# Encoder layer with sixteen experts: a third group of blocks by seven products, and the down chunks between the products

**Trace summary.** The page is one execution under the profiler, slowest core; times in us unless marked ns, Lnnn a source line. Parts: engine busy times, 40 slices in busy tenths (PEclk is TensorE's granted clock), DMA queues, the critical chain, the costliest instruction groups (busy, mean ns, idle before and its releaser), DMA issues.

```text
span 3050.5 us, 43187 instructions
## 1 busy us (share of the span) xinstructions
PE 2978.3 (98%) x15416; PEld 2518.6 (83%) x15416; DVE 2356.9 (77%) x2327; ACT 1686.0 (55%) x2045; POOL 725.3 (24%) x373
## 2 busy tenths in 40 slices
PE   8999999999959999999999999999999999999998
PEld 7998999988847888888888888888888888888886
DVE  6545999986674597887979779797877979778778
ACT  3225888861223465565656556565555656556566
POOL 2445241401130032130303203031230303204000
PEclk9999999999979999999999999999999999999999
DMA  6332011123354465755657566665855657566686
GB/s 221 109 123 65 12 32 32 36 74 128 117 192 160 152 221 177 264 180 208 192 192 248 182 227 198 215 205 179 270 173 208 201 193 237 187 236 193 209 290 246
DMA packets 371435, 532.68 MB, mean 175 GB/s; under 512 B 36624, under 2 KB 311824, under 8 KB 371344
## 3 DMA queue, kind: packets, MB, share of 16 engines
q1 hardware_dynamic: 356464, 488.47, 47.0%
q0 software_dynamic: 10656, 38.80, 4.7%
q10 hardware_dynamic: 4224, 4.19, 0.4%
HBM read 470.59 MB, written 60.82 MB: 174 GB/s over the span
## 4 chain that ended last, share of the span: by engine, by line
PE 85%; DVE 5%; issue 4%; POOLq 2%; POOL 1%; DVEq 1%; ACT 1%; DMA 0%; SPq 0%; ACTq 0%
PE ps_y L1200 22%; PE ps_gu L1142 16%; PE ps_gu L1132 11%; PE ps_y L1142 10%; PE ps_y L1132 6%; PE ps_o L1008 6%; PE ps_pv L947 3%; PE ps_t L935 3%; PE ps_x L1168 2%; PE ps_s L853 1%; PE ps_s L852 1%; DVE nmax L1834 1%; POOLq L2310 1%; PE ps_x L1122 1%; POOLq L2302 1%
## 5 line engine op out<-in xcount | busy, mean ns | idle before, releaser
L2020 DVE TENSOR_TENSOR w_l<-w_raw,w_h 128x2048 fp32r<-128x2048 f32 x464 | 1050.3, 2285 | 188.6 <-ACT w_h L1572 188.0
L1572 ACT ACTIVATE w_h<-w_raw 128x2048 fp32r<-128x2048 f32 x468 | 888.4, 1914 | 312.7 <-DVE w_raw L2027 140.6
L2411 POOL TENSOR_TENSOR idx_s<-idx_e,no_shift 128x2 uint32<-128x2 uint32 x15 | 71.4, 4761 | 1411.4 <-ACT xg L1607 1411.4
L1200 PE MATMUL ps_y<-w_h,hh 128*128 128x512 f32 x1008 | 319.3, 398 | 0.0
L1200 PE MATMUL ps_y<-w_l,hh 128*128 128x512 f32 x1008 | 311.8, 390 | 0.0
L1200 PE MATMUL ps_y<-w_h,hl 128*128 128x512 f32 x1008 | 311.1, 390 | 0.0
L1142 PE MATMUL ps_gu<-w_h,x_h 128*128 128x512 f32 x704 | 278.2, 395 | 0.0
L1142 PE MATMUL ps_gu<-w_h,x_l 128*128 128x512 f32 x704 | 274.6, 390 | 0.0
L1142 PE MATMUL ps_gu<-w_l,x_h 128*128 128x512 f32 x704 | 274.1, 389 | 0.0
L2027 DVE TENSOR_TENSOR w_raw<-w_raw 128x2048 f32<-128x2048 f32 x112 | 255.7, 2283 | 0.0
L2414 POOL DMA_INDIRECT acc_d<-xg,idx_s x30 | 247.3, 8242 | 17.2 <-issue 17.2
(11 more groups left out here) (365 smaller groups left out, 6512.9 us busy)
## 6 DMA issues: line engine op xcount, KB each, us to landing
w_raw<-in_w_gate SPq DMA_DIRECT2D x256, 512.0 KB, 4.5
w_raw<-in_w_up SPq DMA_DIRECT2D x256, 512.0 KB, 6.2
w_raw<-in_w_down SPq DMA_DIRECT2D x128, 1024.0 KB, 5.8
xin<-in_x SPq DMA_DIRECT2D x16, 512.0 KB, 5.7
xln_d<-xln SPq DMA_DIRECT2D x16, 512.0 KB, 5.6
res<-xln_d SPq DMA_DIRECT2D x16, 512.0 KB, 3.2
h_d<-hid SPq DMA_DIRECT2D x16, 512.0 KB, 2.6
acc_d<-acc SPq DMA_DIRECT2D x16, 512.0 KB, 2.6
```

Source lines behind the costliest of these rows:

```text
L1200: last = nc.tensor.matmul(ps_y[g][:, c2 * 512:(c2 + 1) * 512], a[:, k, tok], w[:, slot, kk * D + c2 * 512:kk * D + (c2 + 1) * 512], start= ...
L1572: nc.scalar.activation(w_h[:, SLOT_OF[kind][n], :], w_raw[:, HOME_OF[kind][c], :], ACT.Copy).then_inc(w_hi, 1)
L2020: nc.vector.tensor_tensor(w_l[:, slot, :], w_raw[:, home, :], w_h[:, slot, :].bitcast(f32), ALU.subtract).then_inc(w_lo, 1)
```

**Timings so far.**

- median of 3 runs: 3056.09 us (3054.78 to 3057.16)
- the profiled execution's own time: 3052.31 us
- its span in the profile: 3050.5 us
- TensorE matmul busy, of the span: 2978.3 us (98%)
- TensorE weight load busy: 2518.6 us (83%)
- VectorE busy: 2356.9 us (77%)
- ScalarE busy: 1686.0 us (55%)
- chain that ended last: TensorE's share: 85%

**Reference program.**

```python
def expert_choice_ffn(x, w_router, w_gate, w_up, w_down):
    ...
    gate, idx = lax.top_k(aff.T, cap)          # cap = 128 tokens of each group
    xe = jnp.take(tok, idx, axis=0)
    h = jax.nn.silu(jnp.einsum('ecd,edf->ecf', xe, w_gate)) * jnp.einsum('ecd,edf->ecf', xe, w_up)
    ye = jnp.einsum('ecf,efd->ecd', h, w_down) * gate[..., None].astype(x.dtype)
    out = jnp.zeros_like(tok).at[idx.reshape(-1)].add(ye.reshape(-1, D))
```

**Patch.** Experts 1 to 14 get three quads in place of two: six blocks go by seven products and two (the four chunks n0 to n3 in the first quad) plainly, 29 products in all. The high and low parts made are 33 for 30, and the weight sums twelve for eight. The down chunks D0 to D4 move between the products of the second and third quad. The four rounds of the next expert's tokens, which came after the third to sixth down chunk, now come after all hidden blocks are split, with half a down chunk after each. In the first quad TensorE takes n0 before t1.0, while the list of parts has t1.0 before n0. `down_part` is the body of `down` for one or both halves of a chunk.

```diff
-        SEVEN_OPS = ("b11", "b21", "t1", "n0", "t2", "n1", "t3", "n2", "b22", "t4", "n3")
-        SEVEN_HOME = {"b11": 0, "b12": 1, "b21": 2, "b22": 3, "n0": 4, "n1": 5, "n2": 6, "n3": 7,
-                      "t1": 1, "t2": 1, "t3": 0, "t4": 2}
-        SEVEN_LOADS = ((2, 0), (1, 0), (2, 1), (1, 1), (0, 0), (0, 1), (3, 0), (3, 1))
-        SEVEN_BLOCK = (1, 2, 0, 3)
-        SEVEN_FREE = (6, 8, 9, 8, 3, 5, 7, 10)
-        SEVEN_HOMES = (0, 1, 2, 3, 4, 5, 4, 5, 0, 4, 1, 3, 2, 5, 2, 5, 2, 4, 0, 1, 2, 3, 4, 5)
-        SEVEN_DONE = (1, 2, 3, 4, 5, 7, 8, 9, 10, 11, 13)
+        SEVEN_OPS = ("b11.0", "b21.0", "t1.0", "n0", "t2.0", "n1", "t3.0", "n2", "b22.0", "t4.0", "n3",
+                     "b21.1", "t1.1", "D0", "b11.1", "t2.1", "D1", "t3.1", "b21.2", "b22.1", "t4.1",
+                     "t1.2", "D2", "b11.2", "t2.2", "D3", "t3.2", "D4", "b22.2", "t4.2", "D5", "D6", "D7")
+        SEVEN_LOADS = ("b12.0", "b22.0", "b21.0", "b11.0", "n0", "n1", "n2", "n3", "b21.1", "b12.1", "b11.1", "b22.1",
+                       "D0", "D1", "b21.2", "b12.2", "b11.2", "b22.2", "D2", "D3", "D4", "D5", "D6", "D7")
+        SEVEN_HOMES = (1, 0, 2, 3, 4, 5, 4, 5, 3, 4, 1, 0, 2, 5, 2, 4, 5, 1, 0, 3, 0, 3, 4, 5)
+        SEVEN_FREE = (8, 8, 9, 6, 3, 5, 7, 10, 20, 16, 17, 19, 13, 16, 29, 25, 26, 28, 22, 25, 27, 30, 31, 32)
+        SEVEN_GU = {"b11.0": 1, "b21.0": 2, "n0": 3, "t1.0": 4, "t2.0": 5, "n1": 7, "t3.0": 8, "n2": 9, "b22.0": 10,
+                    "t4.0": 11, "n3": 13, "b21.1": 14, "t1.1": 15, "b11.1": 16, "t2.1": 17, "t3.1": 18, "b21.2": 19,
+                    "b22.1": 20, "t4.1": 21, "t1.2": 22, "b11.2": 23, "t2.2": 24, "t3.2": 25, "b22.2": 26, "t4.2": 27}
+        SUM_HOME = {"t1": "b12", "t2": "b12", "t3": "b11", "t4": "b21"}
+        F_OF = (1, 0, 2, 3, 4, 5, 6, 7)
+        QUADS = 3
+        GU_SEVEN = SEVEN_GU["t4.2"]
...
+            def first_quad(e):
+                written(e, 0)
+                product(CHAIN, quad(0, 0), *ready(e, "b11.0"), True, True)
+                product(SECOND, quad(1, 0), *ready(e, "b21.0"), True, True)
+                pe.wait_ge(y_ready, GROUPS * e - 1)
+                plain_block(e, "n0", 0, 0, False)
+                plain_block(e, "n0", 0, 1, True)
+                pe.wait_ge(s_split, 2 * e)
+                product(OTHER, mixed(0), *ready(e, "t1.0"), True, True)
+                copied(e, 0, 1)
+                added(e, 0, 1)
+                product(CHAIN, mixed(1), *ready(e, "t2.0"), False, True)
+                plain_block(e, "n1", 1, 0, True)
+                plain_block(e, "n1", 1, 1, True)
+                copied(e, 0, 2)
+                product(CHAIN, mixed(3), *ready(e, "t3.0"), False, True)
+                hidden_transposes(e, 0)
+                written(e, 2)
+                plain_block(e, "n2", 0, 0, False)
+                plain_block(e, "n2", 0, 1, True)
+                added(e, 0, 2)
+                product(OTHER, mixed(2), *ready(e, "b22.0"), False, True)
+                copied(e, 0, 3)
+                product(CHAIN, quad(1, 1), *ready(e, "t4.0"), False, True)
+                plain_block(e, "n3", 1, 0, True)
+                hidden_transposes(e, 1)
+                plain_block(e, "n3", 1, 1, True)
+
+            def second_quad(e):
+                product(SECOND, quad(1, 0), *ready(e, "b21.1"), True, True)
+                hidden_transposes(e, 2)
+                added(e, 0, 3)
+                product(OTHER, mixed(0), *ready(e, "t1.1"), True, True)
+                written(e, 8)
+                pe.wait_ge(y_ready, GROUPS * e)
+                down_part(e, SEVEN, 0, (0,))
+                product(CHAIN, quad(0, 0), *ready(e, "b11.1"), True, True)
+                down_part(e, SEVEN, 0, (1,))
+                copied(e, 1, 1)
+                product(CHAIN, mixed(1), *ready(e, "t2.1"), False, True)
+                hidden_transposes(e, 3)
+                down(e, SEVEN, 1)
+                copied(e, 1, 2)
+                product(CHAIN, mixed(3), *ready(e, "t3.1"), False, True)
+                added(e, 1, 1)
+                product(SECOND, quad(1, 0), *ready(e, "b21.2"), True, True)
+                added(e, 1, 2)
+                product(OTHER, mixed(2), *ready(e, "b22.1"), False, True)
+                copied(e, 1, 3)
+                product(CHAIN, quad(1, 1), *ready(e, "t4.1"), False, True)
+
+            def third_quad(e):
+                added(e, 1, 3)
+                product(OTHER, mixed(0), *ready(e, "t1.2"), True, True)
+                down_part(e, SEVEN, 2, (0,))
+                written(e, 12)
+                product(CHAIN, quad(0, 0), *ready(e, "b11.2"), True, True)
+                down_part(e, SEVEN, 2, (1,))
+                copied(e, 2, 1)
+                product(CHAIN, mixed(1), *ready(e, "t2.2"), False, True)
+                hidden_transposes(e, 4)
+                down(e, SEVEN, 3)
+                hidden_transposes(e, 5)
+                copied(e, 2, 2)
+                product(CHAIN, mixed(3), *ready(e, "t3.2"), False, True)
+                down_part(e, SEVEN, 4, (0,))
+                added(e, 2, 2)
+                product(OTHER, mixed(2), *ready(e, "b22.2"), False, True)
+                copied(e, 2, 3)
+                down_part(e, SEVEN, 4, (1,))
+                product(CHAIN, quad(1, 1), *ready(e, "t4.2"), False, True)
...
             def stage_e7(e):
                 pe.wait_ge(x_lo, XR * (e + 1))
-                for q in range(QUADS):
-                    seven_products(e, q)
-                pe.wait_ge(hf_ready, GROUPS * FBLK * e + (2 * FBLK - 2))
-                for m in range(KF // 2):
-                    down(e, SEVEN, m)
-                    if m < 2:
-                        hidden_transposes(e, FBLK - 2 + m)
-                    if 2 <= m < 2 + XR:
-                        x_round(e + 1, m - 2, False)
+                first_quad(e)
+                second_quad(e)
+                third_quad(e)
+                hidden_transposes(e, 6)
+                down(e, SEVEN, 5)
+                hidden_transposes(e, 7)
+                pe.wait_ge(h_split, FBLK * e + FBLK)
+                x_round(e + 1, 0, False)
+                for n in range(1, XR):
+                    down_part(e, SEVEN, 6 + (n - 1) // 2, ((n - 1) % 2,))
+                    x_round(e + 1, n, False)
+                down_part(e, SEVEN, 7, (1,))
 
             expert_steps(pe, stage_e, stage_e7)
...
+                for n in range(XR):
+                    x_hi_copy(e + 1, n, False, after == SEVEN)
+                    if n < 2:
+                        w_hi_copy(after, e + 1, n)
+                if after == SEVEN:
+                    mixed_hi(e)
+                w_hi_copy(after, e + 1, 2)
                 y_out(e, False)
+                w_hi_copy(after, e + 1, 3)
 
             expert_steps(act, stage_e, stage_e7)
...
+                lo("t2.0")
+                add_part(0, 0, 1, SEVEN_GU["b21.0"], SECOND)
+                sum_3(e, 0)
+                lo("n1")
+                lo("t3.0")
+                lo("n2")
+                sum_4(e, 0)
+                lo("b22.0")
+                hidden_free(e, 0)
+                for g in range(GROUPS):
+                    hidden(e, g, hf[:, 0, g, :], PLAIN[g][:, FB:2 * FB], False)
+                lo("t4.0")
+                add_part(0, 2, 3, SEVEN_GU["t3.0"], OTHER)
+                hidden_lo(e, 0)
+                lo("n3")
+                hidden_free(e, 1)
+                hidden(e, 2, hf[:, 1, 1, :], partial[:, 2, FB:2 * FB], True)
+                lo("b21.1")
+                add_part(0, 1, 2, SEVEN_GU["b22.0"], OTHER)
+                hidden(e, 3, hf[:, 1, 0, :], partial[:, 1, FB:2 * FB], True)
+                sum_1(e, 1)
+                lo("t1.1")
+                hidden_free(e, 2)
+                hidden(e, 4, hf[:, 0, 0, :], partial[:, 0, FB:2 * FB], False)
+                hidden(e, 5, hf[:, 0, 1, :], CHAIN[:, FB:2 * FB], False)
+                lo("D0")
+                hidden_lo(e, 1)
+                hidden_free(e, 3)
+                hidden(e, 6, hf[:, 1, 0, :], PLAIN[0][:, FB:2 * FB], False)
+                hidden(e, 7, hf[:, 1, 1, :], PLAIN[1][:, FB:2 * FB], False)
+                sum_2(e, 1)
+                lo("b11.1")
+                lo("t2.1")
+                hidden_lo(e, 2)
+                sum_3(e, 1)
+                sum_4(e, 1)
+                lo("D1")
+                add_part(1, 0, 1, SEVEN_GU["b21.1"], SECOND)
+                lo("t3.1")
+                hidden_lo(e, 3)
+                lo("b21.2")
+                lo("b22.1")
+                sum_1(e, 2)
+                add_part(1, 2, 3, SEVEN_GU["t3.1"], OTHER)
+                lo("t4.1")
+                hidden_free(e, 4)
+                hidden(e, 8, hf[:, 0, 1, :], partial[:, 2, FB:2 * FB], True)
+                lo("t1.2")
+                add_part(1, 1, 2, SEVEN_GU["b22.1"], OTHER)
+                hidden(e, 9, hf[:, 0, 0, :], partial[:, 1, FB:2 * FB], True)
+                hidden_free(e, 5)
```

(217 more changed lines are left out.)

144 lines of the change are left out of this document (26 added, 118 removed).

**After the run.** Change in run time: +9.7%.

The changed kernel takes 3352.97 us, median of 4 runs (3347.81 to 3360.66), against 3056.42 us before: a ratio of 1.0973, 95% interval 1.095 to 1.0996. It is 296.6 us slower, where 3208 us was predicted. The profiled execution took 3360.66 us, its span 3358.8 us.

What follows compares the result with a forecast made beforehand. TensorE was taken to bound the experts. Waits of 13.6 us less 2.7 us saved, net 10.9 us for 13 experts, 142 us, plus perhaps 10 for VectorE order, gave 3208 us against 3056.42 us before; range 3140 to 3280.

Steps and rivals of the forecast that it cites:

- The chain: First quad: from the fourth token round to n0's low part 18.2 us, TensorE has 8.8 us of work, idles about 9.4 us.
- The small waits of the tail: Same tail, about 4 us more: last hidden split 1.7, two token rounds waiting for splits behind weight passes 0.9 and 1.6.
- The saved product: TensorE in each of 14 experts: 29 products in place of 30 save 2.72 us each, 38 us.
- tight VectorE order in the later quads adds perhaps 10: Later quads: VectorE's list has hardly any slack left, which adds perhaps 10 us to the kernel's time.
- VectorE's total of 124 us: VectorE per expert: three more low parts and four more sums, plus small additions, about 124 us against 128.5 us of TensorE.
- The strongest way to the other side: Tail: passes overlap so TensorE never waits and the saved product counts alone, 3018 us; faster was given 0.07.

**Why the prediction was right in direction and half of the size.**

**Main cause.** The four rounds that transpose the next expert's tokens moved to the last two down chunks, and n0, whose low part came to stand at the end of the serial chain that follows them, became TensorE's third product: TensorE waits 9.2 us for it. With these moves alone, made in the kernel before, with none of the third quad's work, the kernel took 3249.25 us against 3057.08 us: 192 us, two thirds of the measured 297 us. The other third is what the third quad itself costs, net of the product that it saves: four waits in the second and third quad, and a wait for the last hidden split that the late rounds alone do not show.

**The chain, right.** The prediction said 18.2 us from the fourth round to n0's low part, and a wait of 9.4 us. Measured: 18.05 us and 9.2 us, in 13 of the fourteen experts, as was said. The steps were priced from the kernel before, where the same chain ran hidden under two down chunks and three products. Having n0 third and not fourth was a part of it: with the old order put back and the late rounds kept, the kernel took 3282.55 us, 70 us less, and 4.9 us of the wait stood ahead of t1 instead.

**The small waits of the tail, right but for 1 us.** Said: 1.7 + 0.9 + 1.6 = 4.2 us per expert. Measured: 1.7 us for the last hidden split and 1.5 us for the token splits, 3.2 us.

**The saved product, not seen apart.** It was priced at 2.72 us per expert from the distance of the matmuls. No run measures it alone; with it, the terms add up as below.

**The step that failed: "tight VectorE order in the later quads adds perhaps 10".** That was under 0.8 us per expert; TensorE waits 6.23 us per expert in the second and third quad, 87 us in fourteen experts. VectorE's total of 124 us was right (123.1 measured), but TensorE waits for single entries of VectorE's list and not for its total. In one stretch of the second quad VectorE is full, 27.35 us of 28.00. TensorE waits only 1.86 us there, though, at the start; in the 70 us that hold all four waits VectorE works 62.49 us and stands still itself, for ScalarE's high parts and for a weight chunk that has not landed:

```profile
2036.00:2064.00 28.00, 26.14 (x120) 21.34 (x119) 27.35 (x19) 17.37 (x17) 0.00 (x0) 1.00 0.32 104
...
2030.00:2100.00 70.00, 63.03 (x283) 50.81 (x282) 62.49 (x43) 37.63 (x35) 0.00 (x0) 1.00 0.43 147
...
DVE w_l L2098 <- ACT w_h L1619: 5.7, 3, 2.3
DVE w_raw L2105 <- DMA w_raw<-in_w_up: 2.1, 1, 2.1
```

So the waits come of load and order together. The load is shown: with eight of the twelve weight sums cut to a quarter, the kernel took 3310.47 us, 42.5 us less, and the waits in all quads fell from 6.95 to 3.2 us per expert. That the order of the lists makes the rest is read from the trace and was not tried. VectorE cannot work ahead while TensorE waits, since the ring has four slots: ScalarE, which makes the high parts for it, stood 9.8 us for a free slot, until TensorE was well past n0 (total us, times, longest in ten experts):

```profile
ACT w_h L1619 <- PE ps_gu L1140: 94.8, 10, 9.8
```

But with the 9.2 us wait removed, by listing n0's part earlier, the waits in the quads stayed.

**Left out: the clock.** The prediction put it at nothing. Behind the wait of 9.2 us the granted clock is 0.50, that is 1.2 of 2.4 GHz, for 5.9 us, and 13 matmuls come 0.427 us apart and not 0.227: 2.6 us per expert. Over the fourteen experts 192 matmuls are slow, some 38 us, 137 of them behind that wait. With n0's part listed earlier, so that the 9.2 us wait is gone, 69 are slow, and the kernel took 3262.93 us, 90 us less. The Trainium skill's page "TensorE: Matmul & The Clock Gate" (Part 1, "Wait — 56ns, not 53.3ns?") gives 426.7 ns from start to start for 512 columns with the array cold and 215.7 ns warm; the trace agrees with the first, and has 227 ns in place of the second.

**The sum.** For an expert in the middle of the run: 9.2 (n0) + 3.2 (tail) + 6.95 (quads) + 2.6 (clock) - 2.72 (product) = 19.2 us. Such an expert takes 153.4 us (the copies out of PSUM start at 1375.8 and, eight experts on, at 2602.7), 22.2 us more than before; the mean of 152.7 us is lower since the first and the last of the fourteen are shorter. Of the rest, some 1.4 us is that each wait is counted from the modelled end of a matmul (0.39 us), while the next would have followed after 0.227 us: nine waits of 0.16 us. 1.6 us is not assigned.

**The strongest way to the other side, not met.** It was that the passes of the tail overlap so far that TensorE never waits and the saved product alone counts (3018 us). They ran one after the other, and the wait for n0 was there in each of ten experts.

What stays open: whether the token rounds could start earlier with memory of their own for their sums was not tried; the last product of the third quad still reads the present expert's tokens, which bounds how early they can go.

**What to carry to other kernels.**

When work is moved up to fill an engine, look at what it used to hide: the down chunks taken out of the tail had covered a serial chain of 18 us over three engines, and saving a product of 2.7 us cost 21.5 us net. Price a queue counter by the last entry that it waits for, and put what does not depend on the chain ahead of it in the list. Here that alone gave back 90 of the 297 us. Weigh a second engine by its list and not by its average: 123 of 153 us looked loose, and yet TensorE's waits for single entries of the list came to 87 us.

**What the hardware showed that was not expected.**

A wait of TensorE cost more than itself in these runs: the granted clock fell to half, and the matmuls behind it came 0.427 us apart. Behind the wait of 9.2 us 13 were slow in the expert that was looked at, and 137 in all fourteen. Short waits can cost too: 55 more stood behind waits of 1.8 and 1.9 us, and with the long wait gone 69 stood behind waits of 1.7 to 2.6 us, though most waits of that length had none behind them. With 56 transposes of 6.27 us and 3.06 us of idle time in place of the long wait, the clock fell 1.5 us after the real work had begun again, and 8 matmuls were slow there; over fourteen experts they were 192 as before. The dummy work moved the fall and did not prevent it.
